# A trunk layer in which the prompt's block runs ahead of the latents and its expert rows are spread over the mixing stages

### What does this kernel compute?

```python
h = modulate(rmsnorm(x, norm1_g), sh1, sc1)
p = h @ w_in
y_hy = hyena_mixer(p[..., :3*D_HY], ...)                 # two long convolutions by FFT
y_ret, S_f, S_b = retention_mixer(rq, rk, rv, rg, ...)   # forward and backward states
x = x + gt1 * (concat([rmsnorm(y_hy), y_ret]) @ w_out)
h2 = modulate(rmsnorm(x, norm2_g), sh2, sc2)
# expert mixer, for the prompt and for the latents
q = (h2 @ w_q).reshape(T, 8, 2, 128)
s = einsum('thpd,hpkd->thpk', q, sub_keys)
v1, i1 = top_k(s[:, :, 0], 16);  v2, i2 = top_k(s[:, :, 1], 16)
top_s, pos = top_k(v1[..., :, None] + v2[..., None, :], 16)    # 16 of 256 pairs
idx = (i1 * 128 + i2) at pos;  gates = softmax(top_s)
a = gelu(einsum('td,tkd->tk', h2, u_tab[idx]))
x = x + gt2 * einsum('tk,tkd->td', gates * a, v_tab[idx])
```

### What does the change do?

The prompt's block goes through retention, convolution, output product, queries and selection before the latents' k, v and gate projections; six tiles of `w_in` are therefore loaded a second time, and the keys and small constants too. The prompt's 128 u rows and 128 v rows are fetched with 3 slots each, and VectorE takes dots and sums at fixed points between the latents' stages (`POINTS`); TensorE's diagonal products are gone. Selection for the latents is split: for the dense blocks it comes before the cells, for the gathered blocks in slices between the dense pairs 0 to 19 (`pair_slices`). The build of the cells has no rows beside it; all row steps lie in the dense pairs (`row_share`). x after mixing goes to DRAM and back.

```diff
-PSLOTS = 6
+EXPERT_PAIR = (3, 9, 14, 19)
+PROMPT_PAIR = 50
+PSLOTS = 3
...
+        POINTS = [("kv", i, 3) for i in range(2, 8)] + [("ret", b, 6) for b in range(1, NB)] + [("conv", i, 3) for i in range(12)]
+        for o in range(2):
+            POINTS += [("freq", 4 * o + g, 3) for g in range(4)] + [("inv", o, 4)]
+        POINTS += [("out", b, 6) for b in range(1, NB)] + [("step", i, 5) for i in range(2)]
...
-        BUILD_ROWS = [(g, g + 1) for g in range(NPAIR)]
-        left = ROWS + TOPK - NPAIR
-        DENSE_ROWS = [(NPAIR + left * p // NPAIR, NPAIR + left * (p + 1) // NPAIR) for p in range(NPAIR)]
+        def row_share(p):
+
+            early = 3 * (min(p, 19) - 4)
+            if p <= 4:
+                return 0
+            return early + (ROWS + TOPK - 45) * max(p - 19, 0) // (NPAIR - 19)
+
+        DENSE_ROWS = [(row_share(p), row_share(p + 1)) for p in range(NPAIR)]
...
+            def prompt_work(lo, hi):
+
+                for n in range(lo, hi):
+                    if n < P:
+                        dve.wait_ge(pu_full[n % PSLOTS], 16 * (n // PSLOTS + 1))
+                        V.tensor_tensor_reduce(out=pu[n % PSLOTS], in0=pu[n % PSLOTS], in1=H2[0], scale=1.0, scalar=0.0,
+                                               op0=ALU.mult, op1=ALU.add, accum_out=pdots[:, n:n + 1]).then_inc(s["pu_used"], 1)
+                    if n < 2 * PSTEP:
+                        continue
+                    m = n - 2 * PSTEP
...
+                    dve.wait_ge(pv_full[m % PSLOTS], 16 * (m // PSLOTS + 1))
+                    v, w = pv[m % PSLOTS], pwgt[:, m:m + 1]
...
+                        V.scalar_tensor_tensor(moe[0], v, w, moe[0], ALU.mult, ALU.add).then_inc(s["pv_used"], 1)
...
+            for j in range(4):
+                for k in range(5):
+                    dense_slice(j, k)
...
+            for g in range(NPAIR):
+                hot_group(g)
...
             for p in range(NPAIR):
...
+                for j, k in pair_slices(p):
+                    row_slice(j, k)
...
                 row_work(*DENSE_ROWS[p])
...
-            def prompt_row(n):
...
-                    ins = MM(ps[:, :], diag[n % DSLOTS], pv[n % PSLOTS][:, j * 512:(j + 1) * 512],
-                             start=(k == 0), stop=(k == PSTEP - 1))
```

More of the change, by code:

```diff
@@ L97, in shape_constants @@
     blocks += [c, s, -s]
-    for q in range(4):
-        for g in (1, 3):
-            blocks += list(waves(freqs[g], P * q + r))
+    for q in range(2):
+        (c1, s1), (c3, s3) = (waves(freqs[g], P * q + r) for g in (1, 3))
+        blocks += [c1, s1, -s1, c3, s3, -c3]
     out["dft_lat"] = np.concatenate(blocks, axis=1)
@@ L172, in seg, with tiles @@
             return v.rearrange(pat, **kw) if pat else v
+        def tiles(area, lo, n):
+            return [seg(area, lo + 512 * i, 512) for i in range(n)]
         convc = sml[:, 16:64]
@@ L295, in build_trunk_layer @@
[L295 to L298, removed]
+        H2 = [seg(HA, 4 * D, D)] + [seg(HA, b * D, D) for b in range(NL)]
+        h2Tp = seg(RA, 7168, D, "p (k t) -> p k t", k=KD)
+        h2T = seg(RA, 6144, 4 * D, "p (b k t) -> p k b t", b=NL, k=KD)
+        keyraw = [seg(RA, lo, 2048, "p (i d) -> p i d", i=NQ) for lo in (4096, 0)]
@@ L312, in build_trunk_layer @@
         junku = seg(TA, 5 * D, D)
-        diag = [seg(DA, 4096 + i * P, P) for i in range(DSLOTS)]
-        rdots = seg(sml, 210, TOPK)
+        junkp = seg(HA, 2 * D, D)
         rgelu = seg(rowg, 0, ROWS)
         rwgt = seg(rowg, ROWS, ROWS)
+        KV = [(0, 0), (0, 1), (1, 0), (2, 0), (3, 0), (4, 1), (3, 1), (2, 1)]
+        SEGS = [(0, 1), (1, 4)]
         order = [("cond",), ("row", 0), ("row", 1), ("conv",), ("ada",), ("row", 2)]
         order += [("hT", b, j) for b in range(NB) for j in range(2)] + [("row", 3), ("mod1",)]
[L322 to L330, removed]
@@ L346, in t_mlp @@
[L346 to L359, removed]
@@ new lines, in build_trunk_layer @@
+        for b in range(1, NB):
+            order += [("score", b + 1)] if b + 1 < NB else []
+            order += [("intra", b)]
+            order += [("cross", b + 1, 0), ("cross", b + 1, 1)] if b + 1 < NB else []
+        order += [("filt", 1, 0, t, d) for t in range(4) for d in range(2)]
+        for i in range(12):
+            order += [("proj", i)]
+            order += [("uback", i - 1)] if i else []
+        order += [("uback", 11)]
+        for o in range(2):
+            order += [("freq", 1, o, g, j) for g in range(4) for j in ((0, 1, 4) if g == 0 else (0, 1))]
+            order += [("filt", 1, 1, t, d) for t in range(4) for d in range(2)] if o == 0 else []
+            order += [("freq", 1, o, g, j) for g in range(4) for j in (2, 3)]
+            order += [("even", o, i) for i in range(4)] + [("inv", 1, o, t) for t in range(4)]
@@ new lines, in build_trunk_layer, with step_slices @@
+        for o in range(2):
+            POINTS += [("freq", 4 * o + g, 3) for g in range(4)] + [("inv", o, 4)]
+        POINTS += [("out", b, 6) for b in range(1, NB)] + [("step", i, 5) for i in range(2)]
+        point_rows, n = {}, 0
+        for name, i, steps in POINTS:
+            point_rows[name, i] = (n, n + steps)
+            n += steps
+        assert n == P + 2 * PSTEP
+        def step_slices(s):
+            j, half = (s - 2) // 2, s % 2
+            return [(j, k) for k in ((2, 3, 4) if half else (0, 1))] if 2 <= s < 10 else []
@@ L538, in weight, with used @@
+        wnum = {name: n for n, (name, _, _) in enumerate(plan)}
+        slot_of = [i for _, _, i in plan]
+        def weight(pe, *name):
+            n = wnum[name]
             pe.wait_ge(w_full[slot_of[n]], 16 * slot_of[:n + 1].count(slot_of[n]))
             return wslot[slot_of[n]]
-        def used(eng, n):
-            eng.sem_inc(w_used[slot_of[n]], 1)
+        def used(eng, *name):
+            eng.sem_inc(w_used[slot_of[wnum[name]]], 1)
         block = ctx.enter_context(nc.Block())
@@ L822, in _, with prompt_center @@
-            rows_out(11)
+            def prompt_center(j):
+                ps = filled(act, tk("up", j))
+                for i in range(4):
+                    c, k = slice(i * P, (i + 1) * P), 4 * j + i
+                    A.activation(uTp[j % 2][:, c], ps[:, c], ACT.Identity, bias=convc[:, 36 + k:37 + k],
+                                 scale=convc[:, 12 + k:13 + k]).then_inc(s["conv_center"], 1)
+            turned_out(0, 0)
+            turned_out(1, 0)
+            prompt_center(0)
@@ L853, in h2T_out, with hyena_root @@
+            spectra(0, 0)
+            spectra(0, 1)
+            def hyena_root(n, lo, hi, z):
+                act.wait_ge(s["z_ready"], z)
+                for b in range(lo, hi):
+                    link(A.activation(junk2[:, 0:512], U[b][0], ACT.Square, accum_out=ssy[:, b:b + 1]))
+                act.sem_inc(s["ssy_ready"], 1)
+                act.wait_ge(s["vary_ready"], n)
+                A.activation(sdy[:, lo:hi], vary[:, lo:hi], ACT.Sqrt).then_inc(s["sdy_ready"], 1)
             def h2T_out(b):
@@ new lines, in queries_out, with scores_out @@
+            def queries_out(i):
+                act.wait_ge(s["q_filled"], i + 1)
+                if i >= 2:
+                    act.wait_ge(s["s_filled"], i - 1)
+                A.copy(qTl[i % 2], bank[4 + i % 2][:, :]).then_inc(s["q_read"], 1)
+            def scores_out(i):
+                j, hh, half = i // 4, i // 2 % 2, i % 2
+                if i % 4 == 0 and j >= 2:
+                    act.wait_ge(s["topk_done"], j - 1)
+                act.wait_ge(s["s_filled"], i + 1)
+                ps = bank[6 + i % 2][:, :].rearrange("p (b n) -> p b n", b=NL)
+                A.copy(scg[:, j, :, hh, half, :], ps[:, 0:NG, :])
+                A.copy(sc[j % 2][:, :, hh, half, :], ps[:, NG:NL, :]).then_inc(s["s_read"], 1)
@@ L967, in cells_out, with hot_scaled, expert_exp @@
                     s["stage_filled"], 1)
+            def hot_scaled(g):
+                act.wait_ge(s["match_ready"], g + 1)
+                for t in range(4 * g, 4 * g + 4):
+                    h = hot2[g % 2][:, t % 4, :]
+                    A.activation(h, h, ACT.Copy, scale=keyT[2][:, t:t + 1]).then_inc(s["hot_ready"], 1)
+            def expert_exp(gates, n):
+                act.wait_ge(s["pair_ready"], n)
+                A.activation(gates, gates, ACT.Exp).then_inc(s["exp_done"], 1)
+            queries_out(0)
+            for i in range(NQ):
+                if i in (2, 4):
+                    prompt_gelu("step", i // 2 - 1)
+                if i + 1 < NQ:
+                    queries_out(i + 1)
+                scores_out(i)
+            expert_exp(GATED, 4)
+            act.wait_ge(s["key_filled"], 1)
+            for j in range(2):
+                ins = A.copy(keyT[j], bank[4][:, j * ND * P:(j + 1) * ND * P])
+            ins.then_inc(s["key_ready"], 1)
+            act.wait_ge(s["key_filled"], 2)
+            A.copy(keyT[2], bank[5][:, 0:ND * P]).then_inc(s["key_ready"], 1)
```

(250 more changed lines are left out.)

1696 lines of the change are left out of this document (770 added, 926 removed).

### What does the profiler show before the change?

How to read it: one execution, slowest core, us unless ns; L and a number is a source line. 1 busy time by engine, 2 the same in 40 slices (tenths; PEclk the granted TensorE clock), 3 DMA queues, 4 the chain that set the end, 5 groups by cost and what they waited for, 6 DMA issues and landing times.

```text
span 2332.0 us, 19497 instructions
## 1 busy us (share of the span) xinstructions
PE 1999.7 (86%) x6686; PEld 1181.5 (51%) x6686; DVE 1463.1 (63%) x2937; ACT 351.4 (15%) x860; POOL 942.6 (40%) x811
## 2 busy tenths in 40 slices
PE   4999898667887999898665549899999999999996
PEld 2444654223643443343254537566666666666663
DVE  1322523774157999999899966556665565555555
ACT  3101222101112211111164430000000000000000
POOL 1000000001002767777457755555555555555530
PEclk8999998889898999999865559999999999999998
DMA  8345211003614999999699999999999999999983
GB/s 312 113 144 189 86 37 36 0 0 109 210 56 164 340 358 368 342 339 327 228 339 383 364 372 362 406 377 408 408 408 408 401 402 408 408 399 402 408 324 127
DMA packets 192753, 657.24 MB, mean 282 GB/s; under 512 B 16143, under 2 KB 32730, under 8 KB 183120
## 3 DMA queue, kind: packets, MB, share of 16 engines
q0 software_dynamic: 114672, 418.94, 47.5%
q1 hardware_dynamic: 77984, 237.06, 26.7%
HBM read 635.97 MB, written 19.97 MB: 281 GB/s over the span
## 4 chain that ended last, share of the span: by engine, by line
PE 37%; DVE 26%; DMA 9%; issue 2%; ACT 1%; SPq 0%; DVEq 0%; ACTq 0%; PEldq 0%
PE bank L1926 16%; PE bank L1940 15%; DMA W<-in_peer_ut 8%; PE bank L1577 4%; DVE RA L1416 4%; DVE RA L1489 3%; DVE TA L1506 2%; DVE W L1416 2%; DVE HA L1537 2%; DVE TA L1323 1%; DVE TA L1334 1%; DVE DA L1326 1%; PE bank L1831 1%; DVE TA L1331 1%; DVE TA L1320 1%
## 5 line engine op out<-in xcount | busy, mean ns | idle before, releaser
L700 POOL DMA_INDIRECT RA<-in_peer_u,RA x256 | 381.1, 1488 | 395.6 <-DVE sml L1489 338.6
L1926 PE MATMUL bank<-RA,W 128*128 128x256 f32 x2048 | 462.4, 385 | 35.6 <-DMA W<-in_peer_ut 35.6
L1926 PEld LDWEIGHTS bank<-RA,W 128*128 128x128 f32 x2048 | 393.8, 193 | 122.4 <-issue 35.5
L1940 PE MATMUL bank<-W,HA 128*128 128x512 f32 x1024 | 449.6, 592 | 0.0
L1506 DVE SCALAR_TENSOR_TENSOR TA<-RA,row_gates,TA 128x1024 f32<-128x1024 f32 x254 | 327.1, 1288 | 1.7
L1489 DVE CUSTOM_DVE_ANT_0 RA<-RA,HA 128x1024 f32<-128x1024 f32 x256 | 313.2, 1223 | 1.0 <-ACT row_gates L948 1.0
L1940 PEld LDWEIGHTS bank<-W,HA 128*128 128x128 f32 x1024 | 194.6, 190 | 218.5 <-issue 215.2
L700 POOL DMA_INDIRECT RA<-in_peer_v,RA x256 | 250.0, 976 | 118.9 <-issue 77.1
L1914 PE MATMUL bank<-HA 128*128 128x128 f32 x512 | 128.7, 430 | 91.2 <-ACT HA L958 91.2
L681 POOL DMA_INDIRECT RA<-in_peer_u,RA x86 | 106.5, 1239 | 202.9 <-DVE RA L1370 121.5
L1914 PEld LDWEIGHTS bank<-HA 128*128 128x128 f32 x512 | 110.9, 317 | 109.1 <-ACT HA L958 99.2
(11 more groups left out here) (296 smaller groups left out, 2280.2 us busy)
## 6 DMA issues: line engine op xcount, KB each, us to landing
W<-in_peer_ut SPq DMA_DIRECT2D x64, 1024.0 KB, 12.3
W<-in_peer_v SPq DMA_DIRECT2D x64, 1024.0 KB, 9.0
W<-in_w_ada SPq DMA_DIRECT2D x12, 2048.0 KB, 12.7
W<-in_peer_wq SPq DMA_DIRECT2D x8, 2048.0 KB, 11.1
cells<-W SPq DMA_DIRECT2D x8, 2048.0 KB, 9.9
W<-in_w_in SPq DMA_DIRECT2D x7, 2048.0 KB, 8.0
W<-in_w_out SPq DMA_DIRECT2D x4, 2048.0 KB, 8.4
DA<-cells SPq DMA_DIRECT2D x8, 1024.0 KB, 20.2
```

Of the source, the lines that this page charges most:

```text
L700: g.indirect_dma_start(out=rows[n % RSLOTS], out_offset=None, in_=io["peer_u" if what == "dot" else "peer_v"], in_offset=bass.IndirectOffs ...
L1926: ins = MM(ps[:, a * ND * P:(a + 1) * ND * P], utile[p % 3][:, a, k, :], h2T[:, k, 1 + NG:NB, :], start=(k == 0), stop=(k == KD - 1))
L1940: ins = MM(bank[2 * b + j][:, :], act_w[p % 2][:, a, b * P:(b + 1) * P], vtile[p % 3][:, a, j * 512:(j + 1) * 512], start=(p == 0 and a == ...
```

### What were the times without the change?

| | |
|---|---|
| median of 3 runs | 2334.85 us (2332.31 to 2342.54) |
| the profiled execution's own time, and its span | 2333.85 us, 2332.0 us |
| TensorE matmul busy | 1999.7 us (86%) |
| VectorE busy | 1463.1 us (63%) |
| GpSimd (issues the indirect DMAs) busy | 942.6 us (40%) |
| ScalarE busy | 351.4 us (15%) |
| DMA | 657.24 MB, mean 282 GB/s |
| mean granted TensorE clock | 0.909 of full speed |

### What was predicted before the run?

VectorE was taken to bound the kernel from 740 to 1395 us, then TensorE with DMA as full. 2335 + 305 (mixing) - 335 (queries, selection, build) + 165 (dense stage) = 2470; predicted 2465 us, range 2330 to 2550.

### Faster or slower?

New time over old: 1.0267, so slower.

The changed kernel takes 2397.75 us (median of 4, 2395.53 to 2403.18), the kernel before 2335.06: ratio 1.0267, 95% interval 1.0237 to 1.0297, slower by 63 us. The profiled execution took 2395.53 us, its span is 2393.7 us.

What follows compares the result with a forecast made beforehand.

Steps and rivals of the forecast that it cites:

- the front: All ahead of the dense stage: mixing 305 us longer, queries, selection and build 335 us shorter, so about even, 30 us shorter.
- The main cause of the slowdown: Dense stage from pair 19 on: 7.6 MB a pair, 19 us at 401 GB/s against 13.8 us of TensorE; 165 us more.
- Light early pairs: Dense pairs before pair 19: they hide part of the late pairs' extra time, leaving 165 us more over 45 pairs.
- The build at 2.3 us a group: Build of the cells: paced by ScalarE, four scalings of 0.39 us and a copy a group, about 2.3 us.
- Mixing that ends at 1045 us, 305 us later: Mixing stages: end near 1045 us instead of 740, from 185 us for the prompt's rows and 120 us for the prompt alone.
- the prompt alone ahead of the latents: Start of mixing: the prompt's block goes first, each weight tile used for one block only, costing 120 us more.
- the prompt's rows on VectorE: Mixing stages: dots and sums bring some 330 us of VectorE work, waits hide 145 us, mixing grows by 185 us.
- Queries and selection: Between mixing and dense stage: queries, selection for the dense blocks and the build together take 320 us instead of 655.
- The other side: Dense stage: DMA full only because TensorE asks, carries 7.6 MB in 14 us; about 2305 us; faster by over 0.5% 0.17.
- the likeliest case: Whole kernel: 2465 us predicted, the dense stage bound by DMA bytes; slower by over 0.5% had chance 0.79.

### Why was the prediction partly wrong?

**Direction: right. Size: wrong.** 2465 us, 130 us slower, was forecast; 2397.75, 63 us slower, was measured, inside the range (2330 to 2550) but half of the change. The step that failed is the sum for the front, all that stands ahead of the dense stage: it was put at 30 us shorter and came out 120 us shorter (the dense stage starts at 1275.2 instead of 1395.1 us). Of these 90 us, 53 lie in the mixing and 37 between it and the dense pairs. The dense stage came out near its forecast, 179 us longer where 165 had been put.

**The main cause of the slowdown: the dense stage is filled with more bytes than DMA carries in TensorE's time. Right.** The forecast had 7.6 MB a pair from pair 19 on, 19 us at 401 GB/s against 13.8 us of TensorE, and 165 us in the sum. The late stretch, 1540 to 2370 us, takes 18.4 us a pair (830 / 45) at 403 GB/s and a DMA share of 1.02, and the stage grew by 179 us, from 915.7 to 1095.1, more than the 120 us by which it starts earlier. The same move made alone in the kernel before (the 64 row steps that stood beside the build put into the dense pairs) made that kernel 27 us slower, 2361.51 us: the dense stage started 100 us earlier and took 128 us more. (These steps hold 64 dots and 48 sums, 112 gathers; the forecast counted 106.) With half of each table tile loaded in the changed kernel it fell to 2274.47 us at an unchanged 407 GB/s, and a sixth slot for rows left it near 2390 us while landings went from 15.2 to 18.0 us. So it is the bytes, not the slots and not TensorE. The Trainium skill says the same of the queues, in "DMA: Bandwidth & Descriptors", section "Issuing engines are not separate DMA queues": transfers started by different engines interleave on the same 16 DMA engines. The trace agrees: rows issued by GpSimd and tables issued by SyncE together stay at 401 to 411 GB/s, and rows come faster when table bytes leave.

**Light early pairs: taken for a relief, and a cost.** The forecast multiplied 45 pairs by 5.2 us, 234 us, and took 69 us off for what the light early pairs hide; no row gave that number. They hid nothing: the first 19 pairs ran at TensorE's pace, 13.9 us each (1275 to 1540 us). That 165 still lies near 179 is in part luck: a late pair took 18.4 and not 19 us, 25 us less in 45 pairs, and the stage before had itself taken 915.7 us and not 64 x 13.8 = 882, another 34 us. Against an even spread the light pairs cost time. The move alone, spread evenly, made the dense stage 1044 us long; the change has the same 272 steps in it and needs 1095. It puts none into the first four pairs and three into each of the next fifteen, so DMA moved only 327 GB/s from 1265 to 1540 us: (408 - 327) x 275 us = 22 MB, 55 us of the later full stretch. Taking four steps instead of three in those fifteen pairs gave 18 us back (2379.51 us); VectorE, which also selects experts there, was then busy 192 of 210 us. That all of the remaining difference is due to this is argued, not shown.

**Front "about even, 30 us shorter": wrong.** Two terms of the sum were too large.

- *The build at 2.3 us a group.* It took 110 us for 64 groups, 1.72 us a group, where 147 us had been put (118 us from its first product to the first dense pair). The forecast added single durations: four scalings of 0.39 us and a copy. With the copy's 0.56 us that is 2.12; no row gives the rest of the 2.3. ScalarE overlaps these instructions, as the trace before already showed: from the first scaling to the end of the copy a group took 1.74 us, and ScalarE was idle 1.83 us in front of it, behind VectorE's rows. One group there with the start of the next, in order of time, and the same of the changed kernel:

```profile
1252.70 1.28 ACT L958 ACTIVATE HA<-HA,RA 128x128 f32<-128x128 f32 x4 [1.83 <-DVE HA L1537]
1253.88 0.56 ACT L966 COPY W<-bank 128x512 f32<-128x512 f32 x1
1256.28 1.28 ACT L958 ACTIVATE HA<-HA,RA 128x128 f32<-128x128 f32 x4 [1.83 <-DVE HA L1537]
```

```profile
1202.43 1.37 ACT L949 ACTIVATE HA<-HA,TA 128x128 f32<-128x128 f32 x4
1203.62 0.66 ACT L942 COPY W<-bank 128x512 f32<-128x512 f32 x1
1204.08 1.37 ACT L949 ACTIVATE HA<-HA,TA 128x128 f32<-128x128 f32 x4
```

  Before, four scalings end 1.28 us after the first starts, not 1.56. That is 0.093 us less for each of the three joints. The Trainium skill, "ScalarE: Activation LUTs", section "What ACT_TABLE_LOAD costs", gives about 93 ns for the overlap of two such instructions in a row; the trace before agrees. After, a group follows the other every 1.65 us.

- *Mixing that ends at 1045 us, 305 us later.* The latents' first query starts at 990.8 instead of 738.9 us, 252 us later. The forecast split its 305 us into 120 us for the prompt alone ahead of the latents and 185 us for the prompt's rows on VectorE (145 of 330 us hidden by waits); no row of the trace stood behind either split. Three stretches of the latents' mixing can be laid side by side: retention, the convolutions' frequency and inverse products, and the output product. Before, without the prompt's rows (the first stretch still holds the prompt's own retention), and then after, with them (from and to, length, busy us of TensorE, its weight load, VectorE, ScalarE, GpSimd; granted clock, DMA share, GB/s):

```profile
232.45:266.45 34.00, 26.01 (x210) 24.04 (x209) 24.64 (x75) 9.14 (x36) 1.62 (x3) 1.00 0.24 86
436.57:582.83 146.26, 115.32 (x248) 48.23 (x249) 82.59 (x131) 16.29 (x31) 6.13 (x10) 0.89 0.13 43
647.65:738.91 91.26, 71.57 (x194) 34.65 (x193) 55.38 (x161) 16.75 (x32) 4.20 (x4) 0.88 0.17 59
```

```profile
402.32:534.58 132.26, 49.89 (x193) 37.11 (x193) 109.20 (x205) 16.59 (x51) 83.94 (x71) 0.56 0.82 285
667.13:860.71 193.58, 114.35 (x249) 47.70 (x249) 163.94 (x237) 17.69 (x34) 81.88 (x69) 0.79 0.64 222
860.71:990.83 130.12, 75.85 (x209) 37.85 (x209) 71.87 (x95) 23.79 (x41) 43.31 (x36) 0.76 0.56 192
```

  They take 184 us more. Some 15 us of it are 16 filter products that stood elsewhere before, so the rows cost about 170 us here, with little more work for TensorE. The fourth stretch, the convolutions' projections, takes 132.6 us after (534.6 to 667.1), with TensorE busy 97.9 of them, so the rows can add at most some 35 us there. By this estimate the rows cost 170 to 205 us, about the 185 put, and the prompt alone 45 to 80 us, where 120 had been put: that is the term that was mis-sized. It is a difference of traces in which other work also moved; no run takes the rows or the prompt's stage out alone. Cutting the prompt's dots and sums to 64 columns took 233 us of VectorE out and brought only 62 us of mixing, as VectorE then waited 185 us for the gathers instead.

**Queries and selection: right.** They were put at 320 us less the build's 147, 173 us, and took 167 (990.8 to 1157.6 us).

**The other side, that DMA was full only because TensorE asked for so much: wrong.** It would have carried 7.6 MB in 14 us and was worth 160 us less than the likeliest case; a late pair took 18.4 us. In every profile with 272 steps in the dense stage DMA moved 399 to 409 GB/s in the late pairs while TensorE waited.

### What carries over to other kernels?

Before work is moved into a stage that its compute engine bounds, count the bytes of that stage against the highest GB/s that the trace shows for a long stretch. Here two limits stood within 3% of each other: TensorE was busy 808.57 of 830 us while DMA had a share of 1.02. The chain before named both, TensorE's two products and the landings of table tiles (1420 to 2250 us):

```profile
by line: PE bank L1926 39.5%; PE bank L1940 38.1%; DMA W<-in_peer_ut 21.8%; SPq L574 0.5%; issue 0.2%
```

Such a stage had no free place, even though VectorE stood idle for 344 of the 830 us. The pace of an engine is read from its instructions in order of time, over many groups, and not from the sum of single durations. And what work costs a stage that it is put beside is read by laying that stage side by side in both traces: thinning the work out can leave its gathers as the limit.

### What did the runs show of the hardware that was not expected?

TensorE's granted clock in the build. Before, beside rows, TensorE was busy 112 of 205 us and was granted 0.52, about the 1.2 GHz level; without the rows it was busy 84 of 110 us and was granted 0.96, near 2.4 GHz. Its 128-column products took 431 and 308 ns in these two builds. With the rows alone taken out of the build of the kernel before, they took 317 ns at a granted 0.92, so this comes of the rows and not of another part of the change. Before, ScalarE sat idle 1.83 us in front of each group, and TensorE stopped in each; without rows the groups follow each other. Taking rows out of the build thus also made its products faster; ScalarE, busy 107 of 110 us, is now the limit there.
